# The convolution's two projections on raw float32 weight blocks instead of split ones

**Profile.** How to read it: one execution, slowest core, us unless ns; L and a number is a source line. 1 busy time by engine, 2 the same in 40 slices (tenths; PEclk the granted TensorE clock), 3 DMA queues, 4 the chain that set the end, 5 groups by cost and what they waited for, 6 DMA issues and landing times.

```text
span 504.7 us, 8358 instructions; the slowest of 8 cores (501.7 to 504.7 us)
## 1 busy us (share of the span) xinstructions
PE 490.0 (97%) x2528; PEld 414.1 (82%) x2528; DVE 383.5 (76%) x494; ACT 331.6 (66%) x471; POOL 40.0 (8%) x72
## 2 busy tenths in 40 slices
PE   7979999999999999999999999999899999999994
PEld 6758888888888888988999888889788878888883
DVE  3787565876987678667988987976934879998983
ACT  5586344437545434588787888767955889888882
POOL 1002210110110000101121001200000100000001
PEclk9999999999999999999999999999999999999998
DMA  7999977646755856549977797899899999997951
GB/s 221 325 341 278 289 230 260 187 143 215 192 188 178 236 157 218 167 111 298 284 237 243 242 253 254 241 337 337 234 331 343 330 319 333 317 286 241 330 192 43
DMA packets 34875, 125.67 MB, mean 249 GB/s; under 512 B 4176, under 2 KB 4304, under 8 KB 34448
## 3 DMA queue, kind: packets, MB, share of 16 engines
q1 hardware_dynamic: 31632, 114.57, 70.6%
q0 software_dynamic: 2912, 10.23, 8.0%
q10 hardware_dynamic: 288, 0.34, 0.2%
HBM read 124.53 MB, written 0.59 MB: 248 GB/s over the span
## 4 chain that ended last, share of the span: by engine, by line
PE 83%; DMA 7%; DVE 3%; issue 2%; ACT 2%; SPq 1%; ACTq 0%; DVEq 0%
PE bank L450 24%; PE bank L452 23%; PE bank L451 23%; DMA raw<-in_weights 7%; PE bank L490 4%; DVE wsp L1105 2%; PE bank L491 2%; PE bank L516 1%; PE bank L673 1%; PE bank L553 1%; ACT wsp L831 1%; SPq L355 1%; PE bank L777 1%; PE bank L659 1%; PE bank L758 1%
## 5 line engine op out<-in xcount | busy, mean ns | idle before, releaser
L831 ACT ACTIVATE wsp<-raw 128x1024 fp32r<-128x1024 f32 x204 | 212.7, 1059 | 98.4 <-PE bank L452 86.7
L1105 DVE TENSOR_TENSOR wsp<-raw,wsp 128x1024 fp32r<-128x1024 f32 x204 | 241.3, 1226 | 19.1 <-ACT wsp L831 18.0
L450 PE MATMUL bank<-wsp,hT 128*128 128x512 f32 x376 | 149.0, 396 | 5.6 <-DVE wsp L1105 3.7
L452 PE MATMUL bank<-wsp,hT 128*128 128x512 f32 x376 | 146.8, 390 | 0.0
L451 PE MATMUL bank<-wsp,hT 128*128 128x512 f32 x376 | 146.5, 390 | 0.0
L450 PEld LDWEIGHTS bank<-wsp,hT 128*128 128x128 f32 x376 | 70.6, 188 | 22.8 <-issue 8.9
L452 PEld LDWEIGHTS bank<-wsp,hT 128*128 128x128 f32 x376 | 70.6, 188 | 15.0
L451 PEld LDWEIGHTS bank<-wsp,hT 128*128 128x128 f32 x376 | 70.7, 188 | 13.8
L450 PE MATMUL bank<-wsp,actT 128*128 128x512 f32 x132 | 53.5, 406 | 0.0
L452 PE MATMUL bank<-wsp,actT 128*128 128x512 f32 x132 | 52.1, 395 | 0.0
L451 PE MATMUL bank<-wsp,actT 128*128 128x512 f32 x132 | 52.1, 394 | 0.0
(11 more groups left out here) (188 smaller groups left out, 580.6 us busy)
## 6 DMA issues: line engine op xcount, KB each, us to landing
raw<-in_weights SPq DMA_DIRECT2D x204, 512.0 KB, 6.9
begin<-in_weights SPq DMA_DIRECT2D x8, 384.0 KB, 8.1
ahead<-in_weights SPq DMA_DIRECT2D x3, 1024.0 KB, 12.1
rep<-rel_dram POOLq DMA_DIRECT2D x32, 64.0 KB, 5.8
xs<-in_x SPq DMA_DIRECT2D x1, 1024.0 KB, 18.4
begin<-in_mem POOLq DMA_DIRECT2D x1, 1024.0 KB, 9.9
begin<-in_memT POOLq DMA_DIRECT2D x1, 1024.0 KB, 15.2
ahead_bias<-in_weights POOLq DMA_DIRECT2D x1, 1024.0 KB, 12.1
```

The lines of the kernel that those rows point to most:

```text
L450: pe.matmul(o, lhs[0], rhs[0], start=start, stop=False)
L452: return pe.matmul(o, lhs[1], rhs[0], start=False, stop=stop)
L831: e.activation(wsp[:, n % SPLIT, 0, :], come(n), ACT.Copy).then_inc(high_made, 1)
L1105: e.tensor_tensor(wsp[:, n % SPLIT, 1, :], come(n), wsp[:, n % SPLIT, 0, :].bitcast(F32), ALU.subtract).then_inc(low_made, 1)
```

**Old kernel.**

- median of 3 runs: 505.98 us (505.51 to 506.11)
- profiled execution, its own time: 506.34 us
- its span, slowest core (all cores): 504.7 us (501.7 to 504.7)
- TensorE matmul busy: 490.0 us, 97%
- TensorE weight load busy: 414.1 us, 82%
- VectorE busy: 383.5 us, 76%
- ScalarE busy: 331.6 us, 66%
- GpSimd busy: 40.0 us, 8%
- DMA: 125.67 MB, mean 249 GB/s
- rounding of a block, ScalarE: 1059 ns each, 204
- subtraction of a block, VectorE: 1226 ns each, 204

**Task.**

```python
x = x + 0.5 * swiglu_ffn(rms_norm(x, ffn1_norm), ffn1_w_gu, ffn1_w_down)
h = rms_norm(x, mix_norm)
q, k, v, c_pre, b_post, u, g_attn, g_conv = split_cols(h @ w_in, IN_WIDTHS)
attn = sliding_window_gqa(q, k, v, positions, rel_bias, sinks)
conv = b_post * short_conv(c_pre * u, conv_w)        # causal, width 3, per channel
merged = sigmoid(g_attn) * attn + sigmoid(g_conv) * conv
x = x + merged @ w_out
x = x + memory_cross_attention(...)
x = x + 0.5 * swiglu_ffn(rms_norm(x, ffn2_norm), ffn2_w_gu, ffn2_w_down)
return rms_norm(x, final_norm)
```

**Modification.** The 16 blocks of the convolution's projections are no longer split. TensorE takes the raw block as plain float32, with a whole float32 copy of the 130 tokens (hF, high plus low), made once on GpSimd: one matmul for each of the 8 tiles of a block where there were two. A raw slot with such a block is fetched anew once its matmuls are done. The result stands whole in its bank, so ScalarE copies it and VectorE has no sum to make. Split slots are counted over the split blocks alone.

```diff
+WHOLE = range(FIRST[("cu", 0)], END[("cu", DT - 1)])
+SPLITS = [n for n in range(BLOCKS) if n not in WHOLE]
+SPLIT_NO = {n: k for k, n in enumerate(SPLITS)}
...
         def lows(n):
-            return low_made, n + 1
+            return low_made, SPLIT_NO[n] + 1
...
                 if k >= RAW:
-                    sp.wait_ge(*lows(RING[k - RAW]))
+                    n = RING[k - RAW]
+                    if n in WHOLE:
+                        sp.wait_ge(block_done, n + 1)
+                    else:
+                        sp.wait_ge(*lows(n))
...
+            pool.wait_ge(h_low, channel(1, DT - 1))
+            pool.tensor_tensor(hF[:, :, :], hT[:, 0, :, 2 * P - CONV_TOK:].bitcast(F32),
+                               hT[:, 1, :, 2 * P - CONV_TOK:].bitcast(F32), ALU.add).then_inc(hF_made, 1)
...
             def conv_columns(n, o):
-                pe.wait_ge(*lows(FIRST[("cu", 0)] + n))
-                conv_tokens = slice(2 * P - CONV_TOK, 2 * P)
+                block = FIRST[("cu", 0)] + n
+                pe.wait_ge(*come_in(block))
                 for kt in range(DT):
-                    w_high, w_low = parts(FIRST[("cu", 0)] + n, kt * P, (kt + 1) * P)
-                    pe.matmul(o[:, 0:2 * CONV_TOK], w_high, hT[:, :, kt, conv_tokens], start=kt == 0, stop=False)
-                    ins = pe.matmul(o[:, 0:CONV_TOK], w_low, hT[:, 0, kt, conv_tokens], start=False, stop=kt == DT - 1)
+                    ins = pe.matmul(o[:, 0:CONV_TOK], come(block)[:, kt * P:(kt + 1) * P], hF[:, kt, :],
+                                    start=kt == 0, stop=kt == DT - 1)
                 ins.then_inc(block_done, 1)
...
# ScalarE's and VectorE's keep
                 for n in range(emitted, min(upto, BLOCKS)):
...
+                    if n in WHOLE:
+                        continue
...
# VectorE
-            def conv_sum(n):
-
-                e.wait_ge(cu_high, n + 1)
-                dst = cuw[:, n // 2 % 2, n % 2, :]
-                e.tensor_tensor(dst, cu_bank(n)[:, CONV_TOK:2 * CONV_TOK], dst, ALU.add).then_inc(cu_summed, 1)
-
...
             for i in range(SLOTS):
-                if i < DT:
-                    after(slot_end(i) - 1)
-                    conv_sum(2 * i)
-                after(slot_end(i))
-                if i < DT:
-                    conv_sum(2 * i + 1)
+                keep(slot_end(i) + SPLIT - 2)
```

More of the change, by code:

```diff
@@ L168, in build @@
         (sil, act, actT, begin, hot, inrange, rep,
-         qtok, att, qT, pt, xqT, kz, vv, cv, ktok, gc, rbc, cuw, cuv, ahead_pad, ahead_weights, ahead) = overlay(
+         qtok, att, qT, pt, xqT, kz, vv, cv, ktok, gc, rbc, cuw, cuv, hF, ahead_pad, ahead_weights, ahead) = overlay(
             [("sil", [P, 2, 2, FC], F32), ("act", [P, 2, 2, FC], F32), ("actT", [P, 2, 2, 2 * FC], F32R),
@@ L176, in build @@
              ("ktok", [P, 2, KVH * HD], F32), ("gc", [P, HALF], F32),
-             ("rbc", [P, 2 * P], F32), ("cuw", [P, 2, 2, CONV_TOK], F32), ("cuv", [P, 2, CONV_TOK], F32)],
+             ("rbc", [P, 2 * P], F32), ("cuw", [P, 2, 2, CONV_TOK], F32), ("cuv", [P, 2, CONV_TOK], F32), ("hF", [P, DT, CONV_TOK], F32)],
             [("ahead_pad", [P, 2 * D + DT * P + 8 * P], F32), ("ahead_weights", [P, 2, BLOCK], F32),
@@ L237, in build @@
         rden_made, values_out = sem("rden_made"), sem("values_out")
-        cu_summed, cu_multiplied, rbc_squared = sem("cu_summed"), sem("cu_multiplied"), sem("rbc_squared")
-        cu_high, cu_made, tap0, tap1, conv_made, conv_turned = (
-            sem(n) for n in ("cu_high", "cu_made", "tap0", "tap1", "conv_made", "conv_turned"))
+        cu_copied, cu_multiplied, rbc_squared = sem("cu_copied"), sem("cu_multiplied"), sem("rbc_squared")
+        hF_made, cu_made, tap0, tap1, conv_made, conv_turned = (
+            sem(n) for n in ("hF_made", "cu_made", "tap0", "tap1", "conv_made", "conv_turned"))
         gate_made = {g: sem(f"{g}_made") for g in GATES}
@@ L287, in lows, with slot, come_in @@
         def lows(n):
-            return low_made, n + 1
+            return low_made, SPLIT_NO[n] + 1
+        def slot(n):
+            return SPLIT_NO[n] % SPLIT
+        def come_in(n):
+            if n // 2 in AHEAD_PAIRS:
+                return ahead_in[AHEAD_PAIRS.index(n // 2)], 16
+            turn, at = divmod(RING.index(n), RAW)
+            return raw_in[at], 16 * (turn + 1)
         def tiles_of(f):
@@ L411, in _ @@
                     pool.wait_ge(rbc_squared, 1)
-                pool.wait_ge(cu_summed, 2 * i + 2)
+                pool.wait_ge(cu_copied, 2 * i + 2)
                 if i >= 2:
@@ L454, in parts @@
             def parts(n, a, b):
-                return [wsp[:, n % SPLIT, part, a:b] for part in range(2)]
+                return [wsp[:, slot(n), part, a:b] for part in range(2)]
             def both(src, kt, cols):
@@ L681, in _ @@
                             pe.wait_ge(mk_made, 3)
+                            pe.wait_ge(hF_made, 1)
                         elif n == 1:
@@ L686, in _ @@
                         else:
-                            pe.wait_ge(cu_summed, n - 2)
+                            pe.wait_ge(cu_copied, n - 2)
                         conv_columns(n, cu_bank(n))
@@ L692, in _ @@
                     if i % 2 == 0 and gate < 3:
-                        pe.wait_ge(cu_summed, 2 * DT - 2 + gate)
+                        pe.wait_ge(cu_copied, 2 * DT - 2 + gate)
                     elif i % 2 == 0:
@@ L823, in keep @@
                 for n in range(emitted, min(upto, BLOCKS)):
[L824 to L831, removed]
+                    if n in WHOLE:
+                        continue
+                    e.wait_ge(*come_in(n))
+                    if SPLIT_NO[n] >= SPLIT:
+                        e.wait_ge(block_done, SPLITS[SPLIT_NO[n] - SPLIT] + 1)
+                    e.activation(wsp[:, slot(n), 0, :], come(n), ACT.Copy).then_inc(high_made, 1)
                 emitted = max(emitted, upto)
@@ L972, in gate_evac, with conv_copy @@
                              scale=rstd[:, 1, 1:2]).then_inc(gate_made[name], 1)
-            def conv_high(n):
+            def conv_copy(n):
                 if n >= 4:
                     e.wait_ge(cu_multiplied, n // 2 - 1)
-                e.activation(cuw[:, n // 2 % 2, n % 2, :], cu_bank(n)[:, 0:CONV_TOK], ACT.Copy).then_inc(cu_high, 1)
+                e.activation(cuw[:, n // 2 % 2, n % 2, :], cu_bank(n)[:, 0:CONV_TOK], ACT.Copy).then_inc(cu_copied, 1)
             def value_out(s):
@@ L987, in _ @@
                     after(slot_end(i) - 1)
-                    conv_high(2 * i)
+                    conv_copy(2 * i)
                 if i - 1 in VALUE_SLOT[1::2]:
@@ L995, in _ @@
                 if i < DT:
-                    conv_high(2 * i + 1)
+                    conv_copy(2 * i + 1)
                 if i == 0:
@@ L1103, in keep @@
                 for n in range(emitted, min(upto, BLOCKS)):
-                    e.wait_ge(high_made, n + 1)
-                    e.tensor_tensor(wsp[:, n % SPLIT, 1, :], come(n),
-                                    wsp[:, n % SPLIT, 0, :].bitcast(F32), ALU.subtract).then_inc(low_made, 1)
+                    if n in WHOLE:
+                        continue
+                    e.wait_ge(high_made, SPLIT_NO[n] + 1)
+                    e.tensor_tensor(wsp[:, slot(n), 1, :], come(n),
+                                    wsp[:, slot(n), 0, :].bitcast(F32), ALU.subtract).then_inc(low_made, 1)
                 emitted = max(emitted, upto)
```

**Predicted.** TensorE was taken as the convolution's limit, waiting for nothing; eight slots gaining 0.13 to 0.19 us each give 1.0 to 1.5 us, reaching the end nearly whole: 505.98 less 1.1, 504.9 us, range 503.2 to 507.2.

**After the run.** The edit hardly moved the run time (-0.22%).

| | before | after |
|---|---|---|
| median time | 505.84 us (20 runs) | 504.67 us (20 runs) |
| ratio, 95% interval | | 0.9978 (0.9970 to 0.9986) |
| profiled execution, its own time | 506.34 us | 506.75 us |
| its span, all cores | 501.7 to 504.7 us | 500.7 to 505.1 us |
| ScalarE, VectorE busy | 331.6, 383.5 us | 316.3, 362.2 us |

The change makes the kernel 1.17 us faster. The profiled execution is not the one to compare: its core 0 lost about 3 us near 400 us, where a raw block came late; the other seven cores end at 500.7 to 502.9 us. Where an experiment further down has no time, or a ratio alone, the clock of one die was lowered in all or most of its executions, so the experiments' table also has the mean span of the cores whose clock was not lowered.

The account below looks back on a forecast made before the run.

Parts of the forecast that it names:

- The splits off the path: Convolution's stage: ScalarE and VectorE have slack, so 16 splits fewer on each, about 1.05 and 1.22 us a block, give nothing directly.
- The sum of the activations on GpSimd: Making the float32 activations on GpSimd happens long before their use and costs nothing.
- The price of a record: Convolution's slots on TensorE: 0.109 to 0.111 us a record, 3.49 to 3.55 us a slot; eight slots gain 1.0 to 1.5.
- the missing sums: VectorE in the convolution: the 16 small sums dropped are off the path and give nothing directly.
- The later transfers: Gates' stage: about five blocks (2.6 MB, 8.3 us of transfer) fetched later; slack after 277 us takes most.
- That bad case: Strongest way to slower: TensorE waits about 3 us for the later transfers, ending near 507.7 us; slower by over 0.2%: 0.22.

Follow-up runs that it names:

- The passes alone: Kernel after the change, with the 16 convolution splits (unused) and VectorE's slot-end waits put back: 505.13 us, ratio 0.9987 to the kernel before.

**Why the prediction was right, and where it was not.**

The change replaces, in the convolution's two projections, each pair of split passes (260 and 130 columns) by one plain float32 matmul of 130 columns on the raw block, and drops the splits of these 16 blocks. It took the kernel from 505.84 to 504.67 us, 0.9978 with an interval of 0.9970 to 0.9986. 504.9 us had been forecast, 1.1 us less than the 505.98 known then.

**The main cause.** TensorE has no idle time in the convolution's stretch, and the plain form is slightly cheaper for it. The chain of waits lists 32 records a slot (a slot is one channel tile, two blocks), two for each plain matmul. They take 3.58 us where 16 pairs took 3.68, 0.8 us for eight slots. Five of the slots are followed by a pass of the attention's scores whose first matmul now takes 0.23 us in place of 0.28, another 0.25 us. Together 1.05 us, and 1.1 us is what the stretch from the first transpose of q to the convolution's transposes lost on every core (66.1 to 65.0). With the splits and VectorE's waits both put back, so that little but the passes differed, the stretch was still 65.0 us and the kernel took 505.13 us against 505.73, a ratio of 0.9987 (0.9978 to 0.9996). With 66 columns in place of 130 that first matmul was back at 0.28 us; why was not followed.

**The splits off the path: right.** The forecast gave nothing for 16 roundings and 16 subtractions less. With them put back alone, VectorE was busy for 31.23 us of the 37 in place of 17.16, the stretch up to the merged sum stayed at 82.4 us, and the mean span of a core was 501.96 us against 502.11. The sum of the activations on GpSimd cost nothing either: it took 2.4 us and was done 21 us before its first use.

**The price of a record: right in kind, wrongly worked out.** The forecast took 0.109 to 0.111 us for a record of 130 columns, from plain records of 128 columns (0.110 us) and of 256 (0.216 us), hence 3.49 to 3.55 us a slot and 1.0 to 1.5 us for eight. But a line through these two values gives 0.112 us at 130 columns, 3.57 us a slot and 0.9 us for eight. That is what came: 0.112, 3.58 and 0.8 us. So the rows held the answer, and the range taken from them was too low.

**Why the two forms lie so close.** This was not seen ahead. With 66 columns in place of 130 a slot still took 3.52 us, 0.110 us a record, so fewer columns give almost nothing below 130. Above it columns count: by the 0.216 us of 256 columns a column costs an estimated 0.84 ns, which makes 0.110 us of 130. In the plain form the floor of a record and the price of its columns are thus about equal here. Each form loads a stationary tile twice, once for each pass of a pair and once for each record of a plain matmul. In the pair the loads start 0.10 to 0.13 us apart, and the pass behind that of 130 columns starts 0.06 us after it. This fits two loads of about 0.110 us as the floor of either form, 0.220 us a tile, of which the pair took 0.230 and the plain matmul 0.224. It is an inference: that the floor is the load, and that it holds for a split pair too, no run tested. If it does, at most 0.01 us a tile, 1.3 us for 128 tiles, was to be had.
The Trainium skill, "TensorE: Matmul & The Clock Gate", section "LDWEIGHTS (loading the stationary operand)", gives a load as its columns over 1.2 in ns, which would be an estimated 107 ns for 128; the measured 110 ns a record agrees. Its section "Back-to-back issue gap" says that matmul and load set the spacing together, and the pair agrees: by the 0.23 us of a pass of 512 columns, its 390 columns would take an estimated 0.175 us and its two loads 0.220, and it took 0.230. The section's figure of about 131 ns at 512 columns is not met by this trace, where such a pass takes 0.23 us.

**The gain outside TensorE's passes: missed.** The forecast read VectorE's part of the diff as the missing sums alone. The edit also took away, in the gates' slots, VectorE's wait for the end of each slot's matmuls. Before, VectorE sat idle 0.7 us for it ahead of the attention's scaling, all its later work up to the merged sum and the splits behind it came later, and TensorE's loads stood still for 0.6 us near 319 us. Without the wait, this is gone: 0.4 us. With the wait put back alone, the stretch up to the merged sum was 82.8 to 82.9 us in place of 82.4 and the idle time was there again; with the wait alone taken away from the kernel before, the stretch was 83.5 in place of 83.9. Beside the plain matmuls this reached the end: the mean span of a core was 502.76 us with the wait put back, and 501.96 us with only the splits put back. In the kernel before it hardly did: 503.07 us without the wait, 503.17 with it.

**The later transfers: right, their size too large.** Holding a raw block until its matmuls are done was thought to move five blocks, 2.6 MB, which the slack behind 277 us would take. With the late release alone in the kernel before, the rate of 240 to 277 us fell from 259 to 206 GB/s on one core and by 46 GB/s over all, an estimated 1.7 MB or a little over three blocks in that stretch. The rate of 300 to 320 us rose from 221 to 277, TensorE's busy time did not change, the stretch stayed at 83.9 us, and the mean span of a core was 503.17 us in both. The feared 3 us of waiting did not come. That bad case had no working for its 3 us, and at 507.7 us (504.9 and 3 would be 507.9) it lay outside the forecast's own range, which ended at 507.2.

**The number: near by luck in part.** Of the 1.1 us forecast, the slots gave 0.8. The score passes added 0.25 us and VectorE's missing wait 0.4 us, neither in the forecast, so 1.5 us were won by the merged sum. At the end it was 1.17 us, where the gain had been taken to arrive nearly whole. The last stretch, behind the cross attention, grew from 113.2 to 113.4 us by the median of the cores. What in it gives 0.2 us back was not followed, nor was what the slowest of eight cores adds. The passes alone gave 0.60 us of time; the agreement of 1.17 with 1.1 is that of a sum with terms missing on both sides.

**What to carry to other kernels.**

Before a product is rewritten for fewer columns, look for the floor of a record in the trace: here a record that loads a 128 x 128 tile took 0.110 us at 66 columns and 0.112 at 130, and halving the columns took 2% off a slot. Take a price between two measured ones from the line through them, and redo it: here it was 0.112 us a record and not 0.109 to 0.111, and so 0.9 us in all and not 1.0 to 1.5. Read every `wait` that a diff drops as a change of its own, also one that seems to belong to the code removed beside it; here such a wait was a third of the stretch's gain. Marks on one core, such as a transpose on either side, repeat to 0.1 us and settle causes that the time of the slowest core can't. The mean span over all cores and executions then shows how much of it arrives.

**What was not expected of the hardware.**

A plain float32 matmul shows as two records, each with its own load of the weights. Its pace hardly depends on columns up to 130: 0.110 us a record at 66, 0.112 at 130, but 0.216 at 256. The attention's values, with 64 columns, take 0.105 us a record; why they are below the 0.110 of 66 columns here was not tried. A score pass behind 32 such records of 130 columns starts with 0.23 us, behind records of 66 columns or the split pairs with 0.28 us.
